# First head's wait narrowed to the keys, three more weight remainders and the queries' factor on GpSimd, norm transposes inside the projection, and the end of the heads rearranged

## What was changed

GpSimd takes the remainders of units UM+8 to UM+20 instead of UM+11 to UM+20: the first between the keys' and the queries' rotation, the second between the keys' root and the queries' root, the others after that. The factor `neg_qscale` is computed on GpSimd after the queries' root. The first head's transposes wait for the normalised keys only. Twelve taps stand where VectorE made a remainder before, and each head has 12 taps instead of 14. The transposes of the norm's second row tile stand inside the first row tile's projection. At the end of the heads, the last two heads' steps move into the last gate unit or ahead of the mean; the variance moves between the halves of the first row tile's product with `w_mla_out`, the row factors between the halves of the second's. ScalarE's program is unchanged.

```diff
--- before.py
+++ after.py
@@ -70,8 +70,8 @@
 
 
 
-EARLY_TAPS = (10, 8)
-POOL_FIRST, POOL_LAST = UM + 11, UM + 20
+EARLY_TAPS = (10, 8, 12)
+POOL_FIRST, POOL_LAST = UM + 8, UM + 20
 N_TAP = CT * (W + 1)
 N_ROPE = 36
 N_ROT = 15
@@ -160,6 +160,7 @@
         krope = small[:, 96:96 + TT * ROPE].rearrange("p (t d) -> p t d", t=TT)
         neg_qscale = ssqk[:, 0:16]
         neg_max = small[:, 80:82]
+        neg_scale = small[:, 93:94]
         psum_h = small[:, 82:84]
         rsum = (small[:, 84:86], small[:, 86:88])
         sgate = gates[:, 0, 0:TT * FC].rearrange("p (t f) -> p t f", t=TT)
@@ -228,6 +229,7 @@
         qk_ms = sem("qk_ms")
         qk_rs = sem("qk_rs")
         qk_norm = sem("qk_norm")
+        qscale_ready = sem("qscale_ready")
         pool_step = sem("pool_step")
         gate_done = sem("gate_done")
         gate_sum = sem("gate_sum")
@@ -413,7 +415,8 @@
             nc.gpsimd.memset(ident[:, :], 0.0).then_inc(const_ready, 1)
             nc.gpsimd.memset(expo[:, :], -0.5).then_inc(const_ready, 1)
             nc.gpsimd.memset(mean_of[:, :], 1.0 / C).then_inc(const_ready, 1)
-            pool.wait_ge(const_ready, 3)
+            nc.gpsimd.memset(neg_scale, -SCALE).then_inc(const_ready, 1)
+            pool.wait_ge(const_ready, 4)
             nc.gpsimd.affine_select(out=ident[:, :], in_=ident[:, :], compare_op=ALU.not_equal, fill=1.0,
                                     base=0, pattern=[[-1, P]], channel_multiplier=1).then_inc(const_ready, 1)
 
@@ -424,6 +427,14 @@
                 for t in range(TT):
                     pool.wait_ge(ms_ready, per_norm(l, n, t))
                     root(rs[:, t:t + 1], ms[:, t:t + 1]).then_inc(rs_ready, 1)
+
+            def split(l, u):
+
+                n = USED[u]
+                pool.wait_ge(whi_ready, l * U_LAYER + u + 1)
+                nc.gpsimd.tensor_tensor(wlo[:, slot(u, RING), 0:n], raw[:, slot(u, RAW), 0:n],
+                                        whi[:, slot(u, RING), 0:n].bitcast(F32),
+                                        ALU.subtract).then_inc(wlo_ready, 1)
 
             with pool.Fori(0, DEPTH) as l:
                 norm(l, 0)
@@ -512,6 +523,10 @@
                 rotate(kr[:, :, 0:HALF], kr[:, :, HALF:ROPE], cossin[:, 0], cossin[:, 1], rot[:, 0, :, 0, :],
                        rot[:, 1, :, 0, :])
 
+
+                unit_waits(pool, l, POOL_FIRST - 1)
+                split(l, POOL_FIRST)
+
                 pool.wait_ge(qk_sq, l * 2 + 1)
                 for t in range(TT):
                     step(nc.gpsimd.tensor_tensor(qtok[:, t, :, NOPE:QK], qtok[:, t, :, NOPE:QK],
@@ -523,16 +538,13 @@
                 assert steps == N_ROT
                 pool.wait_ge(qk_ms, l * 2 + 2)
                 root(rsqk[:, 16:32], ssqk[:, 16:32]).then_inc(qk_rs, 1)
+                split(l, POOL_FIRST + 1)
                 root(rsqk[:, 0:16], ssqk[:, 0:16]).then_inc(qk_rs, 1)
-
-
-                unit_waits(pool, l, POOL_FIRST - 1)
-                for u in range(POOL_FIRST, POOL_LAST + 1):
-                    n = USED[u]
-                    pool.wait_ge(whi_ready, l * U_LAYER + u + 1)
-                    nc.gpsimd.tensor_tensor(wlo[:, slot(u, RING), 0:n], raw[:, slot(u, RAW), 0:n],
-                                            whi[:, slot(u, RING), 0:n].bitcast(F32),
-                                            ALU.subtract).then_inc(wlo_ready, 1)
+                pool.wait_ge(qk_rs, (l + 1) * 2)
+                nc.gpsimd.tensor_tensor(neg_qscale, rsqk[:, 0:16], neg_scale.to_broadcast([P, 16]),
+                                        ALU.mult).then_inc(qscale_ready, 1)
+                for u in range(POOL_FIRST + 2, POOL_LAST + 1):
+                    split(l, u)
                 pool.wait_ge(lnv_ready, l + 1)
                 root(rs, ms).then_inc(lnr_ready, 1)
                 norm(l, 2)
@@ -693,7 +705,7 @@
                 if h == 0:
 
                     pe.wait_ge(pool_step, (l + 1) * N_ROT)
-                    pe.wait_ge(qk_norm, (l + 1) * 2)
+                    pe.wait_ge(qk_norm, l + 1)
                 else:
                     pe.wait_ge(qkt_ready, l * (2 * H) + 2 * h)
                 for j, tok in enumerate((qtok, ktok)):
@@ -764,14 +776,16 @@
 
             def mixer(l):
 
-                for t in range(TT):
-                    norm(l, 1, t)
+                norm(l, 1, 0)
+                for t in range(TT):
                     for h in range(2):
                         u = UM + M_PR + h
                         if t == 0:
                             unit_waits(pe, l, u)
                         pe.wait_ge(nlo, per_norm_half(l, 1, t, h))
                         for k in range(4):
+                            if (t, h, k) == (0, 1, 2):
+                                norm(l, 1, 1)
                             for m in range(2):
                                 ins = products(bank[:, 2 * t + m, 0:PR // 2], hT(4 * h + k, t),
                                                wt(u, 4 * PR, 4, k, slice(m * PR // 2, (m + 1) * PR // 2)),
@@ -827,6 +841,10 @@
                             elif g > 1:
                                 pe.wait_ge(gate_sum, l * 8 + ((g - 2) * 2 + t + 1))
                         for k in range(4):
+                            if (u8, t, k) == (H - 1, 1, 2):
+                                head_values(l, H - 2)
+                            if (u8, t, k) == (H - 1, 1, 3):
+                                head_probs(l, H - 1)
                             ins = products(bank[:, b0 + t, :], hT(4 * kh + k, t), wt(u, 2048, 4, k, slice(0, 512)),
                                            start=(kh == 0 and k == 0), stop=(kh == 1 and k == 3))
                         if t == 1:
@@ -837,13 +855,12 @@
                             head_probs(l, u8 - 1)
                             head_scores(l, u8)
                         if t == 1:
-                            if u8:
+                            if u8 == 0:
+                                head_scores(l, 0)
+                            elif u8 < H - 1:
                                 head_values(l, u8 - 1)
-                            else:
-                                head_scores(l, 0)
-                head_probs(l, H - 1)
+                head_values(l, H - 1)
                 mean(l)
-                head_values(l, H - 1)
 
                 for t in range(TT):
                     if t == 0:
@@ -867,14 +884,14 @@
                     nc.tensor.matmul(bank[:, 6, 0:SEQ], mean_of[:, :], qkT[:, 0, 0:SEQ], start=True,
                                      stop=True).then_inc(lnb_done, 1)
 
-                variance()
-
-                pe.wait_ge(xc_ready, l + 1)
                 for t in range(TT):
                     pe.wait_ge(ot_lo, l * 2 + t + 1)
+                    if t == 0:
+                        pe.wait_ge(xc_ready, l + 1)
 
                     pe.wait_ge(gate_sum, l * 8 + (6 if t == 0 else 8))
-                    rows_out(l, UM + M_MLA, 2, hT, t, 2 - 2 * t, mla_done, between={1: root_rows} if t == 0 else {})
+                    rows_out(l, UM + M_MLA, 2, hT, t, 2 - 2 * t, mla_done,
+                             between={1: variance} if t == 0 else {1: root_rows})
                 pe.wait_ge(c_lo, l + 1)
                 def y_turn(t):
 
@@ -895,7 +912,7 @@
                 rows_out(l, UM + M_WO, 4, hT, 1, 2, acc_done, between={3: lambda: norm(l, 2, 0)})
 
             pe.sem_inc(unit_free, RING)
-            pe.wait_ge(const_ready, 4)
+            pe.wait_ge(const_ready, 5)
             pe.wait_ge(dve_const, 1)
             keep_busy(10)
             with pe.Fori(0, DEPTH) as l:
@@ -1338,7 +1355,6 @@
                 one()
                 conv_gate(0, 4)
                 dve.wait_ge(lat_lo, (l + 1) * 4)
-                one()
                 taps(EARLY_TAPS[0])
 
                 def sums(j):
@@ -1353,20 +1369,16 @@
                 sums(0)
                 taps(EARLY_TAPS[1])
                 sums(1)
-                one()
+                taps(EARLY_TAPS[2])
                 dve.wait_ge(qk_rs, l * 2 + 1)
                 dve.wait_ge(kr_ready, (l + 1) * 2)
                 tok = ktok[:, :, :, :]
                 r = rsqk[:, 16:32].rearrange("p (t h) -> p t h", t=TT).unsqueeze(3)
                 nc.vector.tensor_tensor(tok, tok, r.to_broadcast([P, TT, H, QK]), ALU.mult).then_inc(qk_norm, 1)
-                one()
                 conv_gate(1, 0)
                 assert next(s) == POOL_FIRST
                 for u in range(POOL_FIRST + 1, POOL_LAST + 1):
                     next(s)
-                dve.wait_ge(qk_rs, l * 2 + 2)
-                nc.vector.tensor_scalar(neg_qscale, rsqk[:, 0:16], -SCALE, None, ALU.mult).then_inc(qk_norm, 1)
-
                 def head_max(h):
                     dve.wait_ge(s_done, l * H + h + 1)
                     if h:
@@ -1374,7 +1386,7 @@
                         dve.wait_ge(pt_done, l * H + h)
 
                     if h == 0:
-                        dve.wait_ge(qk_norm, (l + 1) * 2)
```

(9 more changed lines are left out.)

## The computation

```python
def mixer(x, l):
    proj = rms_norm(x, mix_norm[l]) @ w_in[l]        # conv 2*512, c_q 256, c_kv 256, k_rope 32, gates 2*1024
    u = a * sigmoid(gate)                            # a, gate: the two conv halves of proj
    u = depthwise_conv(u, conv_w, width=31) + conv_b
    y_conv = silu(layer_norm(u)) @ w_conv_out
    q = rms_norm(c_q) @ w_uq                         # 8 heads x 96
    kv = rms_norm(c_kv) @ w_ukv                      # 8 heads x (64 + 64)
    q, k = rms_norm(q, q_norm), rms_norm(concat(k_nope, k_rope), k_norm)   # per head
    q, k = rope(q), rope(k)                          # last 32 of 96
    p = softmax(mask(q @ k.T * 96 ** -0.5))          # chunk-causal, chunk 64
    y_mla = (p @ v) @ w_mla_out
    y = gates[0] * y_conv + gates[1] * y_mla         # gates = sigmoid(proj + gate_bias)
    return x + y @ w_out[l]
```

## The kernel as it stood

| what | us |
|---|---|
| median of 3 runs | 1129.79 (1128.6 to 1131.14) |
| the profiled execution, its time | 1126.41 |
| the profiled execution, its span | 1124.6 |
| TensorE busy in the span | 1092.7 (97%) |
| VectorE, ScalarE, GpSimd busy | 662.5, 514.6, 210.6 |
| TensorE idle before L702 (transposes of a head's queries and keys) until L1368, in total | 12.3, 2 times |
| TensorE idle before the projection's matmuls (L546), first layer, until the norm's remainders | 0.98 |
| one remainder of a unit on VectorE (L1179), mean | 2.288 |
| one remainder of a unit on GpSimd (L533), mean | 4.583 |
| loads of 512 KB from `w_in`, issue to landing | 4.7 |

### Its profile

The page is one execution under the profiler, slowest core; times in us unless marked ns, Lnnn a source line. Parts: engine busy times, 40 slices in busy tenths (PEclk is TensorE's granted clock), DMA queues, the critical chain, the costliest instruction groups (busy, mean ns, idle before and its releaser), DMA issues.

```text
span 1124.6 us, 15859 instructions
## 1 busy us (share of the span) xinstructions
PE 1092.7 (97%) x5328; PEld 908.8 (81%) x5328; DVE 662.5 (59%) x854; ACT 514.6 (46%) x644; POOL 210.6 (19%) x252
## 2 busy tenths in 40 slices
PE   8999999997999999999989999999989999999998
PEld 4888888896888888888868888888878888888886
DVE  4654555589967455545365554556899665545543
ACT  4543434566554344434354443435656624434431
POOL 3810000148530000000048000002476200000000
PEclk9999999998989999999999999999989999999999
DMA  7746556356435175565437546564564343565450
GB/s 243 260 160 215 186 163 239 108 195 217 151 128 187 32 248 188 168 210 192 141 114 253 190 156 217 195 202 137 174 199 165 133 150 113 191 220 186 156 180 38
DMA packets 134494, 196.81 MB, mean 175 GB/s; under 512 B 6944, under 2 KB 105504, under 8 KB 134432
## 3 DMA queue, kind: packets, MB, share of 16 engines
q1 hardware_dynamic: 132560, 192.39, 51.3%
q10 hardware_dynamic: 1872, 3.67, 1.0%
HBM read 194.98 MB, written 1.05 MB: 174 GB/s over the span
## 4 chain that ended last, share of the span: by engine, by line
issue 59%; PE 27%; POOL 10%; DVE 3%; POOLq 0%; ACT 0%; DVEq 0%
PE bank L546 8%; PE bank L548 8%; PE bank L547 8%; POOL small L439 3%; DVE bank L1289 2%; POOL small L421 1%; POOL ang L459 1%; POOL ang L453 1%; POOL ang L458 1%; POOL ang L446 1%; PE bank L611 0%; POOL wlo L533 0%; POOL htok L500 0%; PE bank L714 0%; POOL htok L499 0%
## 5 line engine op out<-in xcount | busy, mean ns | idle before, releaser
L1179 DVE TENSOR_TENSOR wlo<-raw,whi 128x2048 fp32r<-128x2048 f32 (+2 forms) x160 | 362.2, 2288 | 119.0 <-ACT whi L917 118.7
L546 PE MATMUL bank<-whi,hThi 128*128 128x512 f32 (+1 forms) x992 | 392.8, 396 | 5.2 <-DVE hTlo L1184 4.6
L548 PE MATMUL bank<-whi,hTlo 128*128 128x512 f32 (+1 forms) x992 | 383.1, 386 | 0.0
L547 PE MATMUL bank<-wlo,hThi 128*128 128x512 f32 (+1 forms) x992 | 382.8, 386 | 0.0
L917 ACT ACTIVATE whi<-raw 128x2048 fp32r<-128x2048 f32 (+1 forms) x180 | 339.3, 1909 | 29.5 <-DMA raw<-in_ffn_w_up 12.3
L546 PEld LDWEIGHTS bank<-whi,hThi 128*128 128x128 f32 x992 | 188.1, 190 | 44.3 <-DVE hTlo L1184 7.3
L548 PEld LDWEIGHTS bank<-whi,hTlo 128*128 128x128 f32 x992 | 187.8, 189 | 37.3
L547 PEld LDWEIGHTS bank<-wlo,hThi 128*128 128x128 f32 x992 | 188.2, 190 | 34.2
L546 PE MATMUL bank<-whi,gThi 128*128 128x512 f32 (+1 forms) x416 | 165.0, 397 | 0.0
L548 PE MATMUL bank<-whi,gTlo 128*128 128x512 f32 (+1 forms) x416 | 161.5, 388 | 0.0
L547 PE MATMUL bank<-wlo,gThi 128*128 128x512 f32 (+1 forms) x416 | 161.4, 388 | 0.0
(11 more groups left out here) (146 smaller groups left out, 781.0 us busy)
## 6 DMA issues: line engine op xcount, KB each, us to landing
raw<-in_ffn_w_gate SPq DMA_DIRECT2D x88, 512.0 KB, 4.1
raw<-in_ffn_w_up SPq DMA_DIRECT2D x88, 512.0 KB, 5.0
raw<-in_ffn_w_down SPq DMA_DIRECT2D x88, 512.0 KB, 4.1
raw<-in_w_in SPq DMA_DIRECT2D x48, 512.0 KB, 4.7
raw<-in_w_out SPq DMA_DIRECT2D x16, 512.0 KB, 3.9
raw<-in_w_in SPq DMA_DIRECT2D x8, 544.0 KB, 4.5
raw<-in_w_mla_out SPq DMA_DIRECT2D x8, 512.0 KB, 3.8
raw<-in_w_conv_out SPq DMA_DIRECT2D x8, 512.0 KB, 3.9
```

The costliest lines, as they stand in the source:

```text
L546: nc.tensor.matmul(out, lh, rh, start=start, stop=False, skip_group_check=skip)
L547: nc.tensor.matmul(out, lh, rl, start=False, stop=False, skip_group_check=skip)
L548: return nc.tensor.matmul(out, ll, rh, start=False, stop=stop, skip_group_check=skip)
L1179: nc.vector.tensor_tensor(wlo[:, slot(u0, RING), 0:n], raw[:, slot(u0, RAW), 0:n], whi[:, slot(u0, RING), 0:n].bitcast(F32), ALU.subtract) ...
```

## A guess before measuring

TensorE was taken to bound the kernel (97% busy), so only its idle time could move. 1129.8 us plus 11 at the heads plus 9 after them gave about 1149 us, range 1137 to 1158.

## Timing with the edit

The edit cost 1.7% of the run time.

The changed kernel takes 1148.76 us (median, 1146.99 to 1149.74) against 1129.59 us of the kernel before: a ratio of 1.0167, 95% interval 1.0152 to 1.0182. It is 19.2 us slower.

What follows compares the result with a forecast made beforehand.

Steps and rivals of the forecast that it cites:

- two mechanisms: First scores held by a late weight-unit load, +11 us; variance and row factors moved late after the heads, +9 us.
- 1129.8 + 11 + 9: Kernel before, plus loss at the heads over two layers, plus loss after the heads: about 1149 us.
- The early wait: First head's transposes: waiting for the keys alone, normalised by about 254, removes TensorE's 6.5 us wait a layer.
- A later wait: First scores: UM+10's remainder ends at 265.0, UM+13's copy starts near 270.2, scores come near 273 instead of 267.46.
- GpSimd slows VectorE: Follow-up rival at the first head: GpSimd's larger share delays the heads; both moves there leave about 1149 us; no chance given.
- The strongest way to the other side: UM+13's load comes in time and the tail is covered, giving 1117 us; chance of a faster kernel 0.10.
- The sizes at the heads: First scores 5 us later a layer, plus about 1 us of lower clock: +11 us over two layers.
- After the heads: Variance (2.3 us) adds on top, late row factors delay w_conv_out 3 to 8 us: 4 to 5 a layer, +9.
- The rearranged last head: End of the heads: an unsized saving at the last head, counted within the 4 to 5 us a layer lost there.
- The norm's transposes: Norm transposes placed earlier: 0.7 us a layer saved, subtracted in the 5 us a layer at the heads.

## Afterwards

### Why the prediction was right

The prediction of 1149 us (1137 to 1158) came within 0.3 us of the measured 1148.76. Its two mechanisms are the ones that the runs show; that the figure is met so closely is luck. Its own terms, 1129.8 + 11 + 9, add up to 1149.8, and the sizes within them were off in both directions, as told below.

**The main cause.** The first head's scores wait 12.2 us a layer for a chain that begins with the remainder of the weight unit UM+10, which GpSimd now makes late; and behind the heads the layer norm's row factors come so late that TensorE waits 3.1 us a layer for the convolution. With the remainders of units UM+9 and UM+10 back on VectorE, and variance and row factors back at their places of before, the kernel took 1126.45 us against 1148.76: 22.3 us less, more than the net loss of 19.2. About 13 us of that belong to the remainders, about 9 to variance and row factors. The kernel before, timed beside it, took 1130.83 us, so the rest of the change gains about 4 us (0.2 to 0.5%).

**The early wait does go.** It was said that waiting for the keys alone removes the 6.5 us a layer ahead of the first head's transposes, the keys being ready at about 254. In the kernel before the wait was 6.5 us in the first layer and 5.8 in the second. The keys were ready at 256.0, TensorE waited 0.16 us, and it reached the transposes 7.1 us earlier, counted from the projection's start in both traces of the first layer.

**A later wait takes it back.** It was said that the first scores wait for ScalarE's copy of a weight unit (UM+13), which is loaded only when an earlier unit's remainder (UM+10) is made, and that this remainder comes late now that GpSimd makes it behind two roots and another remainder. The remainder was forecast to end at 265.0 and ended at about 263.6, mainly as the keys' root took 2.91 us and not 3.9; the copy at 270.2, measured 269.04; the scores near 273, measured 271.72, against 267.46 before. Swapping two lines of ScalarE's program, so that the first head's copy no longer stood behind that unit, cut TensorE's wait from 12.2 to 4.9 us a layer and the time from 1148.76 to 1142.95; making the remainder ahead of the queries' root cut the wait to 9.0 us and the time to 1145.32. Neither changed any engine's work, so this chain is shown. That GpSimd slows VectorE is true but not the cause: the keys' normalisation took 4.57 us instead of 1.76, and TensorE waited 0.16 us for it. The strongest way to the other side, that this load comes in time, was not met.

**The sizes at the heads.** Forecast were 5 us a layer by the later scores and about 1 by the clock, written as 11 in all. The scores came 3.8 us later in the first layer and 3.2 in the second, by the projection's start; the heads behind them took 2.3 us longer (at a clock of 0.94 instead of 1.00) and 1.0 us longer (0.97 instead of 1.00). That makes 6.1 and 4.1, 10.2 us in all. The delay was overestimated in both layers and the clock underestimated in the first, and the errors nearly cancel.

**After the heads.** It was said that the variance comes on top of a wait that it used to fill, that the row factors come too late to be covered, and that this costs 4 to 5 us a layer. TensorE idles 2.82 us where the variance stood, then 3.09 us for the convolution's remainder. With the two put back at their places of before, and nothing else, the kernel took 1139.81 us, 9 us less. Not all of the 2.82 us is the wait that the variance used to fill: the mean now comes last, so ScalarE's squares come late and its copy of the heads' transposed outputs stands behind them (at 333.39, the transposes being done at 332.0). And the variance takes 1.7 us, not the forecast 2.3. In the profiled executions the stretch from the last head's scores to the next norm grew by 5.5 us in the first layer and 6.9 in the second, so the term was somewhat small by the traces and right by the medians. What it lacked is matmuls at the lower clock behind the waits: 33.4 us against 31.7 for the product with `w_conv_out` and the next ones in the first layer; in the second the stage of the product with `w_mla_out` went from 11.5 us at a clock of 1.00 to 17.9 at 0.92.

**The rearranged last head.** The prediction counted a saving here and gave it no size. None is left: TensorE reached the transposes of the heads' outputs 0.9 us sooner in the first layer and 0.1 in the second, but with the remainders and the rows put back it then waited 1.53 us a layer for the squares of the variance, and from the last scores to the next norm each layer took 0.9 us longer than in the kernel before.

**The norm's transposes.** 0.7 us a layer were forecast; the idle time of 0.98 us ahead of the second row tile became 0.25 us ahead of the transposes. That is the forecast size, in the trace of the first layer alone; it was not run by itself. Nor were the smaller number of taps in each head and unit UM+8 on GpSimd.

### What to carry to other kernels

Where an engine's program puts a weight's copy ahead of an activation's copy, the whole buffer ring behind the weight stands on the activation's path: follow it back (slot, load, remainder, who makes it, and what stands ahead of that) before moving work to an engine that looks idle. Work that fills a wait on the bottleneck engine is free only in its place; moved behind the wait, it adds its own length (1.7 us here), and what depends on it starts later too. Value a wait removed by what ends next: 6.5 and 5.8 us went here, and 12.2 came in each layer a few microseconds behind.

### What the runs showed of the hardware

**The port between GpSimd and VectorE.** While GpSimd subtracted in SBUF from 249.79 to 254.4, VectorE's `ktok` normalisation, issued at 251.45, took until 256.02: 4.57 us, against 1.76 in the kernel before, where no subtraction ran beside it. GpSimd's next operation, the queries' root on as many elements, started 1.65 us before that end and in turn took 4.41 us where the keys' root had taken 2.91. From the changed kernel's timelines:

```profile
246.91 2.91 POOL L424 TENSOR_TENSOR small<-small,expo 128x16 f32<-128x16 f32 x1 [1.67 <-DVE small L1367]
...
251.45 4.57 DVE L1377 TENSOR_TENSOR ktok<-ktok,small 128x1536 f32<-128x1536 f32 x1
...
256.76 5.58 DVE L1306 SCALAR_TENSOR_TENSOR bank<-cu,vec,bank 128x256 f32<-128x256 f32 x14
```

From the timeline of the kernel before:

```profile
254.00 1.76 DVE L1361 TENSOR_TENSOR ktok<-ktok,small 128x1536 f32<-128x1536 f32 x1 [2.90 <-POOL small L421]
...
258.59 4.05 DVE L1368 TENSOR_SCALAR small<-small 128x16 f32<-128x16 f32 x1
```

The taps, with one input and the output in PSUM, kept their 0.40 us each beside GpSimd. In the kernel before, the 128x16 `tensor_scalar` of the queries' factor took 4.05 us, up to the end of the first of GpSimd's subtractions from 258.12 on; on the same shape another one took 0.17 us with no subtraction beside it. That was most of the wait of 6.5 us that the change set out from. The Trainium skill, page "SBUF — State Buffer", section "Who interferes with whom", says that a VectorE instruction with two inputs in SBUF contends with a GpSimd instruction that reads SBUF, and that one with at most one input in SBUF does not, outside the two-port performance modes, which a `tensor_scalar` can enter. The trace agrees on the first two: 4.57 against 1.76 us, and 0.40 us for each tap. The 4.05 us of the `tensor_scalar` fit the last, but no run here shows which mode it ran in.

**The clock behind a wait.** After most waits of 3 to 12 us, at once or after a few of them, the 128x512 matmuls started 0.43 us apart for a while and then 0.23 again. Two stretches of the changed kernel, one of each kind, show a granted clock of 0.50 and of 1.00, which are the levels of 1.2 and 2.4 GHz:

```profile
336.00:338.90 2.90, 2.90 (x8) 2.30 (x7) 0.00 (x0) 2.77 (x3) 0.00 (x0) 0.50 0.00 0
342.00:346.00 4.00, 4.00 (x19) 3.31 (x18) 0.48 (x2) 0.00 (x0) 0.08 (x1) 1.00 0.00 0
```

How many were slow did not follow the wait's length: behind the same 3.09 us at `w_conv_out` the second layer's stretch of 148 matmuls took 31.8 us in the changed kernel (clock 1.00) and 33.4 (0.95) in the one that made the remainder of UM+10 ahead of the queries' root. The Trainium skill, page "TensorE: Matmul & The Clock Gate", section "Wait — 56ns, not 53.3ns?", gives 426.7 ns from start to start at the lower level and 215.7 at the higher for 512 columns; the trace agrees on the first (0.43 us) and shows slightly more on the second (0.23 us).
